# Pacing the expert row gathers: each of rows 20 to 28 waits for the row three ahead of it

## The chip, the cores and the metric

The kernel runs on all 8 cores of one Trainium2 chip. Each core computes 32 of the 256 tokens from its own copy of the inputs; the cores exchange nothing, but they read the same kind of traffic from the chip's memory at the same time. The metric is the device time in microseconds of the slowest core. Everything is float32.

## The reference

One decoder layer over x (1, 256, 1024). First a mixer sub-layer (block attention with 8 heads, a 4-head mLSTM, gates, an output projection), then the part that the change touches, an expert layer that retrieves single-neuron experts by product keys:

```
h = rms_norm(x, ffn_norm_w)
q = h @ peer_w_query                    # (256, 8 heads, 256)
s1, s2 = first half of q . keys_1, second half of q . keys_2       # 128 scores each
v1, i1 = top_k(s1, 16);  v2, i2 = top_k(s2, 16)
sc, ci = top_k(v1[:, None] + v2[None, :], 16)
expert = i1[ci // 16] * 128 + i2[ci % 16]      # one of 16384
g = softmax(sc)
out = sum over 8 heads, 16 experts of  g * gelu(w_down[expert] . h) * w_up[expert]
return x + out
```

w_down and w_up have 16384 rows of 1024 floats each. Every token and head picks its own 16 rows of both.

## The kernel before, in words

**Stages.** For most of the time the kernel streams weights. 19 chunks of 2 MB go through a ring in SBUF of 6 chunk slots (`ring`), issued by SP on its own DMA queue; TensorE, ScalarE, VectorE and POOL work them off into the mixer, the output projection and the expert queries. Then the same ring, seen as 12 slots of 8 KB per partition (`gring`, GRING = 12), takes the experts.

**Expert rows.** On a core, 32 tokens times 4 heads make the 128 partitions, and 2 head groups times 16 choices make GATHERS = 32 "rows", numbered i = 0 to 31. Row i is one gather: each of the 128 partitions fetches its own expert's down and up vector, 8 KB side by side, 1 MB in all. POOL issues it (line 351 of the profile) on the second DMA queue; its landing raises the semaphore `row<slot>` by 16, one for each of the 16 DMA engines. The last three rows (LAST = 29, so 29 to 31) are issued in nine pieces (line 354): the three down halves of 512 KB, the up halves of rows 29 and 30, and the up half of row 31 as four column pieces of 128 KB.

**What follows a row.** VectorE waits for the row, multiplies its down half by the token and sums (line 845), ScalarE applies gelu (line 471), VectorE spreads the weighted result (line 835), and TensorE multiplies it with the row's up half into an accumulator, 8 matmuls (line 1117), and raises `up_done`. After the last column pieces VectorE copies the result out in two halves (line 851) and SP stores it. A few matmuls on line 1123 (FILL) have no result; they keep TensorE busy.

**Order on POOL.** Before its issue, row i waits for `up_done` to reach i - 11, that is, for the slot to be free. The loop also runs through that wait for rows 29 to 31, so all nine pieces come after `up_done` has reached 20, row 19's matmuls. POOL does nothing else after the first row is issued.

Of the kernel before, what the change touches and what calls it, by code (L numbers as in the profile page):

```python
# [60 lines left out]
GRING = RING * CE // EXPERT  # L61
# [16 lines left out]
LAST = GATHERS - 3  # L78
# [5 lines left out]
PIECES += [("col%d" % j, GATHERS - 1, D + COLS * j, COLS) for j in range(GH)]  # L84
SPREADS = 3
FILL = {LAST - 3: (512,), LAST - 2: (512, 512), LAST - 1: (512,) * 5, LAST: (256,)}
GF = 32
GHALF = 64

# [8 lines left out]
def build(nc, a, out):  # L98
# [5 lines left out]
    def S(name):  # L104
        if name not in sems:
            sems[name] = keep.enter_context(nc.semaphore(name))
        return sems[name]
# [21 lines left out]
    with keep:  # L129
# [106 lines left out]
        def bank(name):  # L236
            return misc[:, MISC[name] % 2, :]
# [5 lines left out]
        def raw_unit(u):  # L243
            n = INDEX[KV_ORDER[u // 2]]
            return ring[:, n % RING, UE * (u % 2):UE * (u % 2) + UE]

        def by_pair(ap):
            return ap.rearrange("p (h t) -> p h t", h=4)
# [43 lines left out]
        @blk.gpsimd  # L292
        def _(pool):
            P = nc.gpsimd
            link = Link(pool, "pool_link")

            def lo(u):
                pool.wait_ge(S("w_hi"), u + 1)
                if u >= 2:
                    pool.wait_ge(S("unit_done"), u - 1)  # L300
                P.tensor_tensor(wlo[:, u % 2, 0:POOL_LO], raw_unit(u)[:, 0:POOL_LO], whi[:, u % 2, 0:POOL_LO].bitcast(f32),  # L301
                                ALU.subtract).then_inc(S("lo_pool"), 1)

            P.memset(eps[:], EPS).then_inc(S("eps_ready"), 1)
            P.memset(meanD[:], 1.0 / D).then_inc(S("ones_ready"), 1)
            P.memset(ones[:], 1.0).then_inc(S("ones_ready"), 1)
            P.memset(meanM[:], 1.0 / MD).then_inc(S("ones_ready"), 1)
            for i, blank in enumerate((1.0, 0.0)):
                P.memset(angles[:, i, :], blank).then_inc(S("angles_blank"), 1)
            P.memset(upk[:, :, 0:CONV - 1], 0.0).then_inc(S("pad_ready"), 1)  # L310
            lo(0)

            pool.wait_ge(S("x_squared"), 1)
            for n in (4, 2, 1):
                link(P.tensor_tensor(sq[:, 0:n], sq[:, 0:n], sq[:, n:2 * n], ALU.add))
            pool.sem_inc(S("x_sq_summed"), 1)
            lo(1)
            lo(2)
            lo(3)
            lo(4)  # L320
            pool.wait_ge(S("k_sigmoid"), 1)
            P.tensor_tensor(cvk, cvk, sgk, ALU.mult).then_inc(S("k_silu"), 1)
            pool.wait_ge(S("q_sigmoid"), 1)
            P.tensor_tensor(cvq[:], cvq[:], sgq[:], ALU.mult).then_inc(S("q_silu"), 1)
            for u in (5, 6, 7):
                lo(u)

            pool.wait_ge(S("rotary_weighted"), 2)
            pool.wait_ge(S("kv_taken"), 6)
            P.tensor_tensor(by_pair(kc), by_pair(kn), cosw.unsqueeze(1).broadcast_to([128, PAIRS, T]),  # L330
                            ALU.mult).then_inc(S("k_cos"), 1)

            pool.wait_ge(S("h2_ready"), 2)
            pool.wait_ge(S("r2_ready"), 1)
            r2 = rb2[:].unsqueeze(1).broadcast_to([128, KD, OWN])
            for j in range(GH):
                P.tensor_tensor(h2rep[:, :, j, :], h2, r2, ALU.mult).then_inc(S("h2_repeated"), 1)  # L337

            for i in range(GATHERS):
                grp, k = divmod(i, TOPK)  # L340
                slot = (i + EXPERT_SLOT0) % GRING
                if i % 8 == 0:
                    pool.wait_ge(S("experts_ready"), i // 8 + 1)
                if i == 0:
                    pool.wait_ge(S("own_done"), len(OWN_ORDER) - 2)
                if i == RING * 2 - 4:
                    pool.wait_ge(S("own_done"), len(OWN_ORDER))
                if i >= GRING:
                    pool.wait_ge(S("up_done"), i - GRING + 1)
                if i < LAST:  # L350
                    P.indirect_dma_start(gring[:, slot, :], None, a["experts"],  # L351
                                         bass.IndirectOffsetOnAxis(ap=expert[:, grp, k:k + 1], axis=0)).then_inc(S("row%d" % slot), 16)
            for col, (name, i, at, n) in enumerate(PIECES):
                P.indirect_dma_start(gring[:, (i + EXPERT_SLOT0) % GRING, at:at + n], None, a["experts"].rearrange("n (b d) -> (n b) d", d=n),  # L354
                                     bass.IndirectOffsetOnAxis(ap=last_rows[:, col:col + 1], axis=0)).then_inc(S("%s_of%d" % (name, i)), 16)
# [119 lines left out]
        def _(dve):  # L475
# [117 lines left out]
            src = own[:, 1, :]  # L593
            for r, at in ((rI, 0), (rLF, GF)):
                link.mark(V.tensor_copy(grow[:, r, :], src[at:at + MH, 0:T]))
            link.settle()
            for r, at in ((rI, GHALF), (rLF, GHALF + GF)):
                link.mark(V.tensor_tensor(grow[:, r, :], grow[:, r, :], src[at:at + MH, 0:T], ALU.add))
# [256 lines left out]
        def _(pe):  # L855
# [89 lines left out]
            for k in range(KD // 2):  # L945
                for half in range(2):
                    pe.wait_ge(S("x_weighted"), k + 1 + KD // 2 * half)
                    for i, at in enumerate((GHALF * half, GHALF * half + GF)):
                        kk = k + KD // 2 * half
# [156 lines left out]
            for i in range(GATHERS):  # L1106
# [13 lines left out]
                if i < GATHERS - 1:  # L1120
                    last.then_inc(S("up_done"), 1)
                for n in FILL.get(i, ()):
                    mm(bank("sc0")[:, 0:n], ident[:], xwf[:, 0:n], start=True, stop=True)  # L1123
# [3 lines left out]
EXPERT_SLOT0 = 2 * ((len(CHUNKS) - 1) % RING + 1)  # L1127
# [74 lines left out]
```

## Time and profile before

| | us |
|---|---|
| median of 3 runs | 239.4 (238.26 to 240.68) |
| the profiled execution | 238.56 |
| its span on the slowest core (core 1) | 236.7 |
| spans of all cores | 234.8 to 236.7 |
| VectorE busy, of the span | 61% |
| TensorE busy, of the span | 67% |
| POOL busy, of the span | 33% |
| the two DMA queues, share of 16 engines | 53.6% and 41.9% |

The span runs from the first to the last instruction of a core; 1.9 us of the execution's own time lie around it. Each core has 16 DMA engines, and "DMA share" is their mean busy share. "Idle before" is how long an engine did nothing ahead of an instruction, and the arrow names what ended that.

### The profile page before, as it was taken

Reading aid. Unit: us, or ns where it says so; the run is one execution under the profiler, and the core shown is the slowest. Engines: PE = TensorE matmul, PEld = TensorE weight load, DVE = VectorE, ACT = ScalarE, POOL = GpSimd, SP = SyncE. Lnnn points to the kernel's source line nnn. Section 1 sums busy time; section 2 is a strip of 40 time slices with the busy share of each in tenths; the row PEclk is TensorE's granted clock in tenths of the full one; section 3 lists DMA queues with packets and bytes.
Section 4 is the critical chain, followed back from the end, with each engine's and each line's share of the span. In section 5 each row is a group of like instructions: output and inputs, shape, how many; then the busy total and the mean of one; then the engine's idle time right before and its main releaser. Section 6 shows DMA issues by size and latency. Waiting matters only on the chain.

```text
span 236.7 us, 4525 instructions; the slowest of 8 cores (234.8 to 236.7 us)
## 1 busy us (share of the span) xinstructions
PE 158.5 (67%) x1866; PEld 108.0 (46%) x1866; DVE 143.3 (61%) x351; ACT 56.0 (24%) x108; POOL 78.5 (33%) x67
## 2 busy tenths in 40 slices
PE   0599899599999987978498461016656432342995
PEld 0179899599789876646367140001111000000231
DVE  1654899998589645333039406988888454555571
ACT  2490705419720322340001002031111000000010
POOL 2069422552800000000304716005688623870000
PEclk9999999889999999799957857555555555555699
DMA  6999999999999999999999999999999999999981
GB/s 185 303 325 339 320 346 335 346 341 349 334 331 357 327 339 336 313 324 342 331 346 305 334 316 332 339 343 335 336 353 346 339 331 324 349 352 328 321 288 31
DMA packets 11308, 76.17 MB, mean 322 GB/s; under 512 B 1360, under 2 KB 1648, under 8 KB 2456
## 3 DMA queue, kind: packets, MB, share of 16 engines
q1 hardware_dynamic: 6200, 42.32, 53.6%
q0 software_dynamic: 5088, 33.56, 41.9%
q8 instruction: 15, 0.25, 0.4%
q14 instruction: 5, 0.04, 0.0%
HBM read 75.74 MB, written 0.13 MB: 321 GB/s over the span
## 4 chain that ended last, share of the span: by engine, by line
DMA 35%; PE 34%; DVE 16%; issue 7%; POOL 4%; ACT 2%; SPq 1%; POOLq 0%; DVEq 0%; ACTq 0%
DMA ring<-in_experts,vm 21%; DMA mkbuf<-in_keysT 10%; PE kv L883 10%; PE own L931 5%; PE kv L885 5%; DMA ring<-in_weights 4%; PE kv L931 4%; DVE mkbuf L565 3%; DVE ring L845 3%; DVE wlo L483 2%; PE kv L1117 2%; POOL ring L351 2%; POOL ring L354 2%; PE kv L1097 2%; PE misc L1078 1%
## 5 line engine op out<-in xcount | busy, mean ns | idle before, releaser
L1117 PE MATMUL kv<-ring,vm 128*32 128x256 f32 x256 | 33.5, 600 | 47.7 <-DVE vm L835 46.6
L845 DVE SCALAR_TENSOR_TENSOR ring<-ring,xT 128x1024 f32<-128x1024 f32 x32 | 39.1, 1221 | 16.9 <-DMA ring<-in_experts,vm 16.9
L351 POOL DMA_INDIRECT ring<-in_experts,vm x29 | 34.1, 1177 | 37.9 <-PE kv L1117 18.3
L1117 PEld LDWEIGHTS kv<-ring,vm 128*32 128x32 f32 x256 | 7.5, 135 | 74.2 <-issue 72.1
L301 POOL TENSOR_TENSOR wlo<-ring,whi 128x704 fp32r<-128x704 f32 x8 | 16.3, 2043 | 28.7 <-ACT whi L374 16.6
L931 PE MATMUL own<-ring,hbuf 128*32 128x128 f32 x512 | 19.6, 306 | 5.2 <-issue 3.0
L471 ACT ACTIVATE vm<-vm 128x1 f32<-128x1 f32 x32 | 6.5, 203 | 67.1 <-DVE ring L845 67.1
L931 PEld LDWEIGHTS own<-ring,hbuf 128*32 128x32 f32 x512 | 16.3, 123 | 8.9 <-issue 6.4
L337 POOL TENSOR_TENSOR xT<-hbuf,rb 128x256 f32<-128x256 f32 x4 | 2.8, 725 | 50.4 <-DVEq L740 50.4
L483 DVE TENSOR_TENSOR wlo<-ring,whi 128x1344 fp32r<-128x1344 f32 x8 | 16.5, 2065 | 4.4 <-ACT whi L374 3.5
L835 DVE TENSOR_SCALAR vm<-pack,vm 128x32 f32<-128x32 f32 x32 | 13.2, 414 | 8.7 <-ACT vm L471 8.4
L374 ACT ACTIVATE whi<-ring 128x2048 fp32r<-128x2048 f32 x7 | 13.4, 1912 | 10.6 <-PE kv L885 5.6
L931 PE MATMUL kv<-ring,hbuf 128*32 128x128 f32 x256 | 12.1, 303 | 5.7 <-issue 5.3
L354 POOL DMA_INDIRECT ring<-in_experts,vm x9 | 11.5, 1281 | 10.1 <-PE kv L1117 7.9
L931 PEld LDWEIGHTS kv<-ring,hbuf 128*32 128x32 f32 x256 | 8.8, 121 | 8.3 <-issue 8.1
L883 PE MATMUL kv<-xhi,whi 128*128 128x256 f32 x64 | 10.2, 304 | 3.2 <-DVE vm L512 2.6
L883 PEld LDWEIGHTS kv<-xhi,whi 128*128 128x128 f32 x64 | 9.1, 208 | 4.1 <-DVE vm L512 2.8
L383 ACT ACTIVATE nat<-own 128x128 f32<-128x128 f32 (+1 forms) x10 | 2.9, 293 | 29.4 <-PE own L931 17.8
L883 PE MATMUL kv<-xlo,whi 128*128 128x256 f32 x64 | 9.7, 299 | 0.0
L950 PE MATMUL own<-xw,pack 128*4 128x256 f32 x32 | 4.0, 573 | 8.5 <-DVE xw L523 8.5
L1123 PE MATMUL misc<-xw,ident 128*128 128x512 f32 (+1 forms) x18 | 9.6, 660 | 0.0
L885 PE MATMUL kv<-whi,xhi 128*128 128x256 f32 x64 | 9.3, 288 | 0.0
(227 smaller groups left out, 264.8 us busy)
## 6 DMA issues: line engine op xcount, KB each, us to landing
ring<-in_weights SPq DMA_DIRECT2D x38, 1024.0 KB, 21.3
xT<-in_xT SPq DMA_DIRECT2D x1, 1024.0 KB, 6.7
mkbuf<-in_keysT SPq DMA_DIRECT2D x1, 1024.0 KB, 23.6
ring<-in_experts,vm POOLq DMA_INDIRECT x38, 24.0
out<-nat SPq DMA_DIRECT2D x2, 64.0 KB, 2.0
pack<-in_pack SPq DMA_DIRECT2D x1, 127.0 KB, 2.7
angles<-in_angles SPq DMA_DIRECT2D x2, 32.0 KB, 20.8
smask<-in_smask SPq DMA_DIRECT2D x1, 32.0 KB, 20.1
```

The costliest lines, as they stand in the source:

```text
L301: P.tensor_tensor(wlo[:, u % 2, 0:POOL_LO], raw_unit(u)[:, 0:POOL_LO], whi[:, u % 2, 0:POOL_LO].bitcast(f32), ALU.subtract).then_inc(S("lo ...
L351: P.indirect_dma_start(gring[:, slot, :], None, a["experts"], bass.IndirectOffsetOnAxis(ap=expert[:, grp, k:k + 1], axis=0)).then_inc(S("r ...
L354: P.indirect_dma_start(gring[:, (i + EXPERT_SLOT0) % GRING, at:at + n], None, a["experts"].rearrange("n (b d) -> (n b) d", d=n), bass.Indi ...
L374: A(whi[:, u % 2, :], raw_unit(u), ACT.Copy).then_inc(S("w_hi"), 1)
L483: V.tensor_tensor(wlo[:, u % 2, POOL_LO:], raw_unit(u)[:, POOL_LO:], whi[:, u % 2, POOL_LO:].bitcast(f32), ALU.subtract).then_inc(S("lo_dv ...
L835: V.tensor_scalar(spread[:, i % SPREADS, :], const("sel"), acted[:, i:i + 1], g[:, grp, k:k + 1], ALU.mult, ALU.mult).then_inc(S("spread"), 1)
L845: V.scalar_tensor_tensor(out=down, in0=down, scalar=1.0, in1=xrep, op0=ALU.mult, op1=ALU.mult, accum_out=dots[:, i:i + 1]).then_inc(S("dot ...
L883: last = mm(dst, w[:, k, at], x[:, k, :], **f)
L885: last = mm(dst, x[:, k, at], w[:, k, :], **f)
L931: last = mm(own_place(o)[OWN * t:OWN * t + OWN, at], x, w[:, k, t], start=k == 0 and i == 0, stop=k == slices - 1 and i == len(acts) - 1)
L1117: last = mm(acc[OWN * j:OWN * j + OWN, :], spread[:, i % SPREADS, :], gring[:, slot, at:at + COLS], start=False, stop=i == GATHERS - 1)
L1123: mm(bank("sc0")[:, 0:n], ident[:], xwf[:, 0:n], start=True, stop=True)
```

## The change

In the loop that issues the rows, POOL gets one more wait for each of rows 20 to 28: it waits until row i - 3 has landed on all 16 DMA engines (the semaphore of that row's slot at its full count). From row 20 on at most three whole rows are thus on the queue at once. The nine pieces of rows 29 to 31 get no such wait of their own; they follow as soon as row 28 is issued and the slot waits, which stay as they are, are met. Nothing else changes: the same bytes, the same order, the same instructions on the other engines.

```diff
 FILL = {LAST - 3: (512,), LAST - 2: (512, 512), LAST - 1: (512,) * 5, LAST: (256,)}
+PACED = 20
 GF = 32
...
                 if i >= GRING:
                     pool.wait_ge(S("up_done"), i - GRING + 1)
+                if PACED <= i < LAST:
+                    pool.wait_ge(S("row%d" % ((i - 3 + EXPERT_SLOT0) % GRING)), 16 * ((i - 3) // GRING + 1))
                 if i < LAST:
                     P.indirect_dma_start(gring[:, slot, :], None, a["experts"],
```

## Rows read from the trace of the kernel before

**Rows 1.** The page: span, DMA share by slice, rate

```profile
span 236.7 us, 4525 instructions; the slowest of 8 cores (234.8 to 236.7 us)
...
DMA  6999999999999999999999999999999999999981
GB/s 185 303 325 339 320 346 335 346 341 349 334 331 357 327 339 336 313 324 342 331 346 305 334 316 332 339 343 335 336 353 346 339 331 324 349 352 328 321 288 31
```

**Rows 2.** Chain that ended last: start us, us, what

```profile
203.78 26.76 DMA ring<-in_experts,vm
...
233.82 0.43 DVE nat L851
```

**Rows 3.** DVE in time, from 188 us: start, us, line; idle before, releaser

```profile
188.76 1.23 DVE L845 SCALAR_TENSOR_TENSOR ring<-ring,xT 128x1024 f32<-128x1024 f32 x1 [1.06 <-DMA ring<-in_experts,vm]
...
191.50 1.23 DVE L845 SCALAR_TENSOR_TENSOR ring<-ring,xT 128x1024 f32<-128x1024 f32 x1 [0.70 <-DMA ring<-in_experts,vm]
...
213.63 1.23 DVE L845 SCALAR_TENSOR_TENSOR ring<-ring,xT 128x1024 f32<-128x1024 f32 x1 [1.47 <-DMA ring<-in_experts,vm]
...
222.90 1.23 DVE L845 SCALAR_TENSOR_TENSOR ring<-ring,xT 128x1024 f32<-128x1024 f32 x1 [1.20 <-DMA ring<-in_experts,vm]
...
229.30 1.23 DVE L845 SCALAR_TENSOR_TENSOR ring<-ring,xT 128x1024 f32<-128x1024 f32 x1
```

**Rows 4.** POOL in time: the issues of rows 0, 20, 27, 28, and of pieces

```profile
127.19 1.12 POOL L351 DMA_INDIRECT ring<-in_experts,vm  x1 [8.40 <-DVE vm L761]
...
174.26 1.44 POOL L351 DMA_INDIRECT ring<-in_experts,vm  x1 [0.27 <-issue]
...
185.77 1.92 POOL L351 DMA_INDIRECT ring<-in_experts,vm  x1 [0.32 <-PE kv L1117]
189.22 1.58 POOL L351 DMA_INDIRECT ring<-in_experts,vm  x1 [1.53 <-PE kv L1117]
198.71 1.82 POOL L354 DMA_INDIRECT ring<-in_experts,vm  x1 [7.91 <-PE kv L1117]
200.79 0.94 POOL L354 DMA_INDIRECT ring<-in_experts,vm  x1 [0.27 <-issue]
...
211.07 1.32 POOL L354 DMA_INDIRECT ring<-in_experts,vm  x1 [0.27 <-issue]
```

**Rows 5.** Stages of core 1: PE, PEld, DVE, ACT, POOL; clock, DMA share, GB/s

```profile
198.00:210.00 12.00, 3.75 (x32) 0.92 (x32) 6.84 (x12) 0.81 (x4) 9.41 (x8) 0.50 0.98 337
...
229.00:229.50 0.50, 0.50 (x2) 0.19 (x1) 0.44 (x2) 0.02 (x1) 0.00 (x0) 1.00 0.91 352
229.50:230.00 0.50, 0.50 (x2) 0.00 (x0) 0.50 (x1) 0.00 (x0) 0.00 (x0) 1.00 0.66 246
230.00:230.50 0.50, 0.14 (x1) 0.00 (x0) 0.50 (x2) 0.00 (x0) 0.00 (x0) 1.00 0.33 131
230.50:231.00 0.50, 0.41 (x8) 0.16 (x8) 0.23 (x3) 0.20 (x1) 0.00 (x0) 1.00 0.18 74
...
232.00:232.50 0.50, 0.50 (x9) 0.18 (x2) 0.00 (x0) 0.00 (x0) 0.00 (x0) 1.00 0.06 25
232.50:233.00 0.50, 0.50 (x5) 0.28 (x4) 0.00 (x0) 0.00 (x0) 0.00 (x0) 1.00 0.02 8
```

**Rows 6.** The same view where the weight queue ends and row 0 starts

```profile
128.50:129.00 0.50, 0.45 (x15) 0.20 (x4) 0.47 (x2) 0.00 (x0) 0.42 (x1) 1.00 0.55 229
129.00:129.50 0.50, 0.19 (x4) 0.14 (x3) 0.47 (x3) 0.00 (x0) 0.50 (x1) 1.00 1.48 279
129.50:130.00 0.50, 0.23 (x4) 0.00 (x0) 0.47 (x2) 0.00 (x0) 0.23 (x2) 1.00 0.76 180
130.00:130.50 0.50, 0.40 (x4) 0.26 (x5) 0.47 (x3) 0.00 (x0) 0.50 (x1) 1.00 0.52 164
```

**Rows 7.** PE weight loads in time: the last two column pieces

```profile
232.84 0.14 PEld L1117 LDWEIGHTS kv<-ring,vm 128*32 128x32 f32 x2 [0.20 <-DMA ring<-in_experts,vm]
233.16 0.14 PEld L1117 LDWEIGHTS kv<-ring,vm 128*32 128x32 f32 x2 [0.18 <-DMA ring<-in_experts,vm]
```

## The prediction

> **What bounds the kernel now.** I read the page first. The DMA engines are at 9 tenths or more from the second slice to the last but two, at some 340 GB/s [rows 1]; no compute engine is above 67% of the span. The chain of waits agrees: it ends with a DMA of 26.8 us, issued at 203.8 and landed at 230.5, a few matmuls, and the copy of the result at 233.8 [rows 2]. So the question for any edit here is whether it alters when the last bytes land.
>
> VectorE's order of time tells the landings, because it waits for each of these rows: row 17 at 188.8, row 18 at 191.5, row 25 at 213.6, row 28 at 222.9 [rows 3]. That is (222.90 - 188.76) / 11 = 3.10 us a row, or 1.05 MB / 3.10 us = 338 GB/s, the rate of the stage [rows 5]. Each row's work on VectorE is 1.2 us [rows 3]; compute follows the queue at ease.
>
> POOL is far ahead of that. Row 20 is issued at 174.3, row 28 at 189.2 [rows 4]; row 28 lands 33.7 us later, so up to eleven rows stand in the queue. The pieces are issued between 198.7 and 212.4 and land behind row 28, the last down half by 229.3 [rows 3]; the wait for `up_done` of row 19 sets their start.
>
> The tail shows the 16 DMA engines apart. The DMA share is 0.91 at 229.0, 0.66 at 229.5, 0.33, 0.18, then 0.06 to 232.5 and 0.02 after [rows 5]. 0.06 is one engine in sixteen. So the first engines are done at about 229.2, most by 230.5, and a single one works until about 232.6: a lead of 3.4 us from first to last.
>
> **The change, step by step.** It removes nothing and adds nine waits on POOL. Behind each of them only the later issues are queued, POOL does nothing else; VectorE and TensorE wait for those rows. No byte, order or size changes. What moves:
>
> Rows 20 to 28. Row 20 now waits for row 17, 188.8 in place of 174.3, 14.5 us later; row 28 waits for row 25, 213.6 in place of 189.2, 24.4 us later. The slot waits were met long before that. Whether this costs time depends on what is still queued at that moment. On the engine that is last with row i - 3 there are two whole rows, 2 x 3.10 = 6.2 us of work. Against it stands the round trip, worked out as four terms:
> - from the last packet to the seen landing: share 0.02 in 232.5 to 233.0 [rows 5], and the last weight load released by a DMA at 233.16 [rows 7], so 0.2 to 0.7 us; I take 0.7.
> - the wait ends and the issue starts: an estimate of 0.1 us, the size of the small gaps in those orders of time.
> - the issue on POOL: 0.94 us alone, 1.44 to 1.92 in the rows that start while VectorE is at line 845, the longest being row 27's [rows 4]. The same landing now releases both, so every paced issue has that company; I take 1.9.
> - from the issue's end to the first packets: row 0 was issued from 127.19 to 128.31 [rows 4]; the share had sunk to 0.55 by 129.0 and jumps after [rows 6]: 0.7 us.
>
> Sum 3.4 us. The slowest engine keeps 6.2 - 3.4 = 2.8 us of queued work and never runs dry. The fastest, 3.4 us ahead, has 6.2 - 3.4 - 3.4 = -0.6 us: it may idle 0.6 us in a row, and that eats its own lead. An engine that is ahead costs nothing by idling; the end is set by the last. Effect on the path: 0, with bounds of -2.1 and +5.4 us, from the rivals below. I take 0, as the 2.8 us is over four fifths of the whole round trip.
>
> Pieces. They start after row 28's issue: 213.63 + 0.1 + 1.9 + 0.27 (the usual gap) = 215.9, instead of 198.7, 17.2 us later. The nine took 13.7 us, 198.71 to 211.07 + 1.32 [rows 4], 1.52 each with the gap. They would end at 229.6, their last packets could flow at 230.3. The slowest engine needs the last column piece's packets only about 0.39 us before its landing at 233.16 less 0.4, so at 232.4: 2.1 us of cover. The down half of row 29 is wanted when row 28 is through, 222.9 on the last engine, 219.5 on the first, and can flow from 215.9 + 1.8 + 0.7 = 218.4. Cost 0 on the path.
>
> The nine waits themselves I estimate at under 0.1 us each, the size of the same small gaps, under 1 us in all and behind 2.8 us of cover. Where the cover is gone, each would count in full.
>
> The Trainium skill, "DMA: Bandwidth & Descriptors", section "Anatomy of one DMA", speaks against this change: it gives a DMA a fixed cost of about 2.0 us, most of it the receipt of the last write before the semaphore moves. The landing here is seen at most 0.7 us after the last packet, so the trace doesn't bear it out. By the page's figure in place of mine the fastest engines would run dry by 1.9 us a row and the slowest would still have 1.5 us left, which makes rival B likelier and the forecast no different.
>
> **The rivals.** A, the engines are evened out, faster. If engines that are ahead idle, the one behind may get more of the memory's rate, and the tail closes. Adding the shares from 229.0 on: 0.5 x (0.91 + 0.66 + 0.33 + 0.18 + 3 x 0.06 + 0.02) = 1.14 us of full work, so an even finish would be at 230.1 rather than 232.6, 2.5 us earlier. But the last piece can't flow before 230.3 by the sum above, and needs 0.4 us and up to 0.4 for the landing: 231.1 against 233.16, so at most 2.1. For it: the stage runs at one rate and the shares are near 1. Against it: only the fastest few engines would ever idle, 0.6 us in 3.1, and the lead of 3.4 us is barely above what the pacing allows. I put it at -1.6: 237.8 us.
> The same page, section "Latency and other measured facts", says that DMA engines 7 and 15 are usually slower, with the place of the descriptor rings as a guess at the cause. The single last engine of the tail agrees with one slow engine; by that rule it would stay slow whatever the others do, and A would give nothing.
>
> B, the queues run dry, slower. Which engine is ahead may change from row to row: one held back 0.6 us in a row then isn't there to be ahead in the next, and the loss is handed on. If each of nine rows passes all of it on, 9 x 0.6 = 5.4 us; half of it, 2.7 us, is the price I give: 242.1 us. A restart is not free: around row 0 the rate fell to 229, 279, 180 and 164 GB/s against 337, (108 + 58 + 157 + 173) x 0.5 / 337 = 0.7 us lost [rows 5, 6]. It decides from where the round trip exceeds 6.2 us less the lead of the engines concerned: 2.8 us for the fastest, against my 3.4, but 6.2 for the slowest. For it: the fastest are beyond that point. Against: the end is the slowest's.
>
> C, the pieces' issue becomes the end, slower. It decides from (232.4 - 0.7 - 215.9) / 9 = 1.76 us a piece, against 1.52 now. If each took the longest, 1.82 + 0.27 [rows 4], nine take 18.8 us and end at 234.7, flow from 235.4, land by 236.2: +3.0 us. Half of that, +1.5: 240.9 us. Long and short pieces (1.82, 0.94) alternate as line 845 comes and goes; its cadence stays at 3.1 us a row, so I hold to 1.52.
>
> D, the waits don't bind. By the rows they do, by 14.5 to 24.4 us; it would need landings some 15 us earlier. It gives 239.4 too.
>
> **How the numbers follow.** The sum is the profiled execution's 238.56 + 0 = 238.6. It lies 0.8 below the median of the three runs, 239.4, and inside their spread; I predict on the median: 239.4, and the rivals above are given so. Chances: forecast 0.54 (within 1 us or so), A 0.18, B 0.14, C 0.12, D 0.02. Range: 237.3 to 242.0, which leaves out the lower quarter of A (0.05) and the upper parts of B and C (0.08 and 0.03). Faster by over 1%, which is about what a measurement of this kernel can tell from no change, means under 237.0: half of A and 0.04 of the forecast's own spread, 0.13. Slower by over 1%, above 241.8: 0.09 of B, 0.07 of C, 0.04 of the forecast, 0.20. Within: 0.67.
>
> **What the profile after would show.** POOL issues rows 20 to 28 every 3.1 us from about 188.8, each some 1.9 us long, released by a DMA; the first piece at about 215.9 and the last one's issue done at about 229.6. VectorE's line 845 starts stay at 3.1 us distance. The DMA share of 186 to 222 stays at 0.97 or more: lower, with rows further apart, is B. In the tail the shares fall more steeply if A holds, and the last landing comes before 232; if C holds, the share drops before the last piece is issued. I would be wrong if the rate itself depends on how many rows are queued, which no row here shows.

## The result: 0.46% slower, where no change was forecast

| | us |
|---|---|
| kernel before, median of 42 runs | 239.32 (238.26 to 240.76) |
| changed kernel, median of 42 runs | 240.38 (238.66 to 241.88) |
| ratio changed / before | 1.0046, 95% interval 1.0031 to 1.0060 |
| its profiled execution: spans of the cores | 235.4 to 237.4 |

The time lies inside the range and inside 1%, yet the kernel is slower by 1.1 us, clear of noise, and the sum had said 0. The profiled executions are both below their medians, 238.56 and 239.22, so what the traces can show of the difference is 0.7 us. Line numbers of the changed kernel are three higher from the new wait on: 848 is VectorE's product (845 before), 354 and 357 are the row and the piece issues.

The page of the changed kernel, the lines that answer to [rows 1]; it is core 4's, 0.1 us shorter than the slowest:

```profile
span 237.3 us, 4533 instructions; the slowest of 8 cores (235.4 to 237.4 us)
...
DMA  6999999999999999999999999999999999999992
GB/s 137 302 327 337 337 330 338 338 342 337 336 356 336 333 347 320 326 311 337 338 351 347 351 308 318 348 334 340 344 338 337 334 319 320 313 330 333 329 316 64
```

Slices 33 to 35, from 190 to 208 us, where the pacing begins, move 319, 320 and 313 GB/s; before they were 331, 324 and 349. The DMA line says 9 tenths throughout: the busy share alone hides it.

POOL of the slowest core (core 3) in time, to set beside [rows 4]:

```profile
172.48 1.44 POOL L354 DMA_INDIRECT ring<-in_experts,vm  x1 [0.27 <-issue]
189.31 1.30 POOL L354 DMA_INDIRECT ring<-in_experts,vm  x1 [15.39 <-PE kv L1120]
192.86 1.30 POOL L354 DMA_INDIRECT ring<-in_experts,vm  x1 [2.26 <-DMA ring<-in_experts,vm]
...
214.55 1.30 POOL L354 DMA_INDIRECT ring<-in_experts,vm  x1 [1.65 <-PE kv L1120]
216.12 0.94 POOL L357 DMA_INDIRECT ring<-in_experts,vm  x1 [0.27 <-issue]
...
229.36 1.44 POOL L357 DMA_INDIRECT ring<-in_experts,vm  x1 [0.27 <-issue]
```

The waits bind as they should: row 20 at 189.3, row 28 at 214.6, the first piece at 216.1, the last one's issue done at 230.8. VectorE on the same core, rows 17, 18, 21, 22 and 25:

```profile
188.57 1.23 DVE L848 SCALAR_TENSOR_TENSOR ring<-ring,xT 128x1024 f32<-128x1024 f32 x1 [1.11 <-DMA ring<-in_experts,vm]
192.12 1.23 DVE L848 SCALAR_TENSOR_TENSOR ring<-ring,xT 128x1024 f32<-128x1024 f32 x1 [1.51 <-DMA ring<-in_experts,vm]
...
201.68 1.22 DVE L848 SCALAR_TENSOR_TENSOR ring<-ring,xT 128x1024 f32<-128x1024 f32 x1 [2.18 <-DMA ring<-in_experts,vm]
204.18 1.22 DVE L848 SCALAR_TENSOR_TENSOR ring<-ring,xT 128x1024 f32<-128x1024 f32 x1 [0.46 <-DMA ring<-in_experts,vm]
...
213.82 1.23 DVE L848 SCALAR_TENSOR_TENSOR ring<-ring,xT 128x1024 f32<-128x1024 f32 x1 [0.91 <-DMA ring<-in_experts,vm]
```

VectorE starts on row 17 at 188.57 and POOL issues row 20 at 189.31: 0.74 us from the landing, which releases both, to the issue, not 0.1. Row 21 lands 4.2 us after row 20 (197.5). The stages of that core and its tail:

```profile
186.00:198.00 12.00, 4.32 (x32) 0.92 (x32) 7.03 (x13) 0.81 (x4) 3.89 (x3) 0.50 0.94 308
198.00:210.00 12.00, 3.77 (x32) 0.92 (x32) 6.54 (x12) 0.81 (x4) 5.16 (x4) 0.50 1.01 317
210.00:222.00 12.00, 5.69 (x34) 1.19 (x26) 6.87 (x12) 0.81 (x4) 7.67 (x6) 0.50 0.98 330
...
231.50:232.00 0.50, 0.50 (x6) 0.16 (x8) 0.00 (x0) 0.00 (x0) 0.00 (x0) 1.00 0.71 205
```

The rate in the paced stages is 308, 317 and 330 GB/s; core 1 of the kernel before had 337 [rows 5]. In the tail 0.71 of the engines are still busy at 231.5, where before it was 0.06 [rows 5]: they now finish together, and later.

The trace also has the 16 landings of every row, one for each DMA engine, though not which engine it was; "first", "median" and "last" are places in that order. Averaged over the 8 cores of one profiled execution each, counted from the median engine's landing of row 16 (us):

```
               row 28 lands on engine         last column piece
               first   median   last  spread   median   last
before         36.12   37.69   39.55   3.4     47.08   49.21
changed        38.36   38.92   39.74   1.4     48.87   49.98
pace_to25      39.32   39.99   41.22   1.9     49.69   51.41
once20         37.53   38.14   39.53   2.0     47.66   49.35
last_three     38.13   38.71   39.39   1.3     48.89   50.68
dot4           36.50   37.32   38.92   2.4     47.41   49.19
depth4         36.44   37.42   40.08   3.6     47.37   49.92
dot3           39.21   39.63   40.53   1.3     49.88   50.98
depth2         46.80   47.14   47.65   0.9     57.48   58.81
late_pieces    36.43   37.79   39.96   3.5     47.71   49.87
later_pieces   35.77   37.27   39.19   3.4     52.05   52.66
```

The two first lines hold most of the story. The pacing did close the engines up, from 3.4 us to 1.4 us, but from the front: by row 28 the first engine lost 2.2 us, the median one 1.2, and the last one gained nothing. The loss comes where the pacing begins: the median engine's distance from row to row was 3.39, 3.47, 3.41, 3.25 for rows 20 to 23 (before 3.21, 3.28, 3.15, 2.88: 1.0 us less in all), and then 3.19 on average to row 28 (before 3.12). Single executions scatter by about 0.7 us in the last column (late_pieces and depth4 against the ratios below), so that column is read with the ratios. The runs other than the first two come from three more sets of executions, each with the kernel before beside it: its median was 242.6 us beside pace_to25, late_pieces, depth4 and depth2, 238.9 beside dot3, dot4, last_three and once20, 239.9 beside depth1 and later_pieces. Lines of one set compare best.

The packets in the trace say how much of the loss is engines that stand still. Over the first 42 us of that count, as a mean of the 8 cores, the 16 engines together were without a packet for this much of the time, and moved this much data, given as the us that it takes at 338 GB/s:

```
              no packet   data moved
before          0.44        41.31
changed         0.75        40.31
dot4            0.48        41.41
once20          0.81        40.85
last_three      1.12        40.15
depth4          0.51        41.23
late_pieces     0.41        41.13
pace_to25       1.04        39.24
dot3            1.27        39.33
depth2          8.04        33.28
```

In the change 0.3 us are standing engines and 1.0 us of data is missing. The rest is packets that take longer on engines that count as busy: between 4 and 40 us of the count a packet of 8 KB took 0.386 us on average before and 0.396 in the change.

### The profile page after: what moved, and what is told of

The parts are those of the page before. It is cut to its first block, busy times and chain, and to the rows that moved or that the text cites. A ratio compares the mean times of both kernels' runs of the same rounds, so it can differ in the third digit from the quotient of the medians.

```text
span 237.3 us, 4533 instructions; the slowest of 8 cores (235.4 to 237.4 us)
## 1 busy us (share of the span) xinstructions
PE 151.4 (64%) x1866; PEld 103.0 (43%) x1866; DVE 145.2 (61%) x351; ACT 56.0 (24%) x108; POOL 77.5 (33%) x67
## 4 chain that ended last, share of the span: by engine, by line
DMA 40%; PE 30%; DVE 16%; issue 6%; ACT 3%; POOL 3%; POOLq 1%; SPq 0%; DVEq 0%; ACTq 0%
DMA ring<-in_experts,vm 23%; DMA ring<-in_weights 17%; PE kv L886 9%; PE kv L888 5%; PE own L934 4%; PE kv L934 3%; DVE mkbuf L568 3%; DVE ring L848 3%; DVE wlo L486 2%; PE kv L1120 2%; POOL ring L354 2%; POOL ring L357 1%; ACT whi L398 1%; ACT whi L377 1%; PE misc L1027 1%
## 5 line engine op out<-in xcount | busy, mean ns | idle before, releaser
L354 POOL DMA_INDIRECT ring<-in_experts,vm x29 | 32.7, 1126 | 63.5 <-DMA ring<-in_experts,vm 28.7
L302 POOL TENSOR_TENSOR wlo<-ring,whi 128x704 fp32r<-128x704 f32 x8 | 16.8, 2102 | 28.4 <-ACT whi L377 15.8
L934 PE MATMUL own<-ring,hbuf 128*32 128x128 f32 x512 | 17.5, 290 | 6.5 <-issue 4.1
L934 PEld LDWEIGHTS own<-ring,hbuf 128*32 128x32 f32 x512 | 15.0, 116 | 9.3 <-issue 6.6
L486 DVE TENSOR_TENSOR wlo<-ring,whi 128x1344 fp32r<-128x1344 f32 x8 | 15.2, 1898 | 4.1 <-ACT whi L377 3.5
L934 PE MATMUL kv<-ring,hbuf 128*32 128x128 f32 x256 | 10.0, 310 | 5.3 <-DMA ring<-in_weights 4.9
L357 POOL DMA_INDIRECT ring<-in_experts,vm x9 | 11.5, 1277 | 2.7 <-issue 2.7
L886 PE MATMUL kv<-xhi,whi 128*128 128x256 f32 x64 | 9.4, 287 | 2.7 <-DVE vm L515 2.4
L886 PEld LDWEIGHTS kv<-xhi,whi 128*128 128x128 f32 x64 | 8.3, 191 | 3.5 <-DVE vm L515 2.6
L888 PE MATMUL kv<-whi,xlo 128*128 128x256 f32 x64 | 9.0, 283 | 0.0
L886 PE MATMUL kv<-xlo,whi 128*128 128x256 f32 x64 | 9.0, 283 | 0.0
```

The lines of the kernel that those rows point to most:

```text
L486: V.tensor_tensor(wlo[:, u % 2, POOL_LO:], raw_unit(u)[:, POOL_LO:], whi[:, u % 2, POOL_LO:].bitcast(f32), ALU.subtract).then_inc(S("lo_dv ...
L886: last = mm(dst, w[:, k, at], x[:, k, :], **f)
L888: last = mm(dst, x[:, k, at], w[:, k, :], **f)
L934: last = mm(own_place(o)[OWN * t:OWN * t + OWN, at], x, w[:, k, t], start=k == 0 and i == 0, stop=k == slices - 1 and i == len(acts) - 1)
```

## The experiments

Three theories were set against each other. **L**: the pieces are issued too late and set the end. **Q**: a short queue costs rate. **R**, sharper, came after the first four runs: engines that lead run dry when only two rows are queued, and what they don't fetch isn't made up by the others; either once, until the leads are gone, or in each paced row. All diffs are against the changed kernel unless said otherwise; ratios are to the kernel before, run beside them.

**pace_to25.** Rows 26 to 28 free again.

```diff
-                if PACED <= i < LAST:
+                if PACED <= i < LAST - 3:
```

> Rows 20 to 25 paced three deep as in the change, rows 26 to 28 issued freely, so the pieces are issued some 8 us earlier. Theory L (late pieces: the end of the changed kernel is set by the issue of the last pieces, whose data lands at the soonest 1.6 us after the issue ends): the loss is gone, ratio to before 0.997 to 1.001. Theory Q (a short queue costs rate: with two to three rows queued the stage moves 323 GB/s instead of 335): six of nine paced rows keep two thirds of the loss, ratio 1.002 to 1.005, rows 20 to 25 some 3.2 us apart.

Measured 1.0052 (1.0026 to 1.0078). The pieces come earlier than in the change, by 4 to 5 us on average rather than 8, the last one lands 5.6 us or more after its issue's end on every core, and the loss is all there: against L. The interval still holds two thirds of the change's loss (1.0031), so this run doesn't tell a price per row from one that is paid once.

**late_pieces.** Against the kernel before.

```diff
+            pool.wait_ge(S("row%d" % ((LAST - 4 + EXPERT_SLOT0) % GRING)), 16 * ((LAST - 4) // GRING + 1))
             for col, (name, i, at, n) in enumerate(PIECES):
```

> The kernel before, rows unpaced, with one wait added: the first piece waits for the landing of row 25, so the nine pieces are issued from about 214 as in the change and the rows keep their deep queue. Theory L: slower like the change, ratio 1.003 to 1.006, the last pieces landing together 1.6 us after the last issue. Theory Q: no change, ratio 0.998 to 1.002.

Measured 0.9986 (0.9960 to 1.0012). Late pieces alone cost nothing here, so L doesn't explain the loss. But the run stops just short of the change: counted from row 16 its last issue ends at 45.0 us on average, the change's at 46.4. In the change the last piece lands on the first engine 1.6 or 1.7 us after that end on 6 of 8 cores, and on the median engine after 1.7 to 2.0 us on five of them; no piece in these runs lands sooner than 1.4 us. Most engines there had nothing else left, as I read it, and waited for the issue. On core 2 even the last engine follows within 1.9 us. Its last issue, and the weight load that the last landing releases:

```profile
230.01 1.41 POOL L357 DMA_INDIRECT ring<-in_experts,vm  x1 [0.30 <-issue]
```

```profile
233.39 0.14 PEld L1120 LDWEIGHTS kv<-ring,vm 128*32 128x32 f32 x2 [0.18 <-DMA ring<-in_experts,vm]
```

A small part of the change's loss can therefore be L's. No run separates it; pace_to25 and once20 have their loss without it.

**depth4** and **depth2.** The wait is for row i - 4, and for row i - 2.

```diff
-                    pool.wait_ge(S("row%d" % ((i - 3 + EXPERT_SLOT0) % GRING)), 16 * ((i - 3) // GRING + 1))
+                    pool.wait_ge(S("row%d" % ((i - 4 + EXPERT_SLOT0) % GRING)), 16 * ((i - 4) // GRING + 1))
```

> Rows 20 to 28 wait for the row four in front. Theory Q: three rows are queued at each issue instead of two, the landing times of rows 20 to 28 return to 3.1 us, ratio 0.998 to 1.001, the engines' spread wider than the 1.3 us of the change. Theory L: the pieces start 3.1 us earlier, so also most of the loss is gone; the two are told apart by the row intervals and by the other runs.

> Rows 20 to 28 wait for the row two in front: only one row, 3.1 us, is queued against a round trip of 3.4 us. Theory Q: every engine runs dry in every row, rows some 3.5 to 4.0 us apart, ratio 1.02 to 1.04. Theory L: the pieces come 3.1 us later, ratio about 1.01, rows still 3.1 to 3.2 us apart.

Measured 0.9997 (0.9972 to 1.0022) and 1.042 (1.0378 to 1.0461). One row more in the queue and the loss is gone, with nine waits still there, so the waits themselves are free; the spread of 3.6 us is then untouched as well. With one row less, row 20 comes 6.0 us after row 19 on the median engine and the rows after it some 4.0 us apart; the ratio is just above what was expected. The stages of depth2's slowest core show open gaps, where the changed kernel's had 0.94 or more:

```profile
198.00:210.00 12.00, 4.33 (x32) 0.90 (x32) 5.31 (x9) 0.61 (x3) 3.90 (x3) 0.50 0.84 262
210.00:222.00 12.00, 2.30 (x20) 0.62 (x24) 5.30 (x9) 0.61 (x3) 3.87 (x3) 0.50 0.75 264
```

**dot3** and **dot4.** POOL waits for VectorE's product of row i - 3, or i - 4: depths in between.

```diff
-                    pool.wait_ge(S("row%d" % ((i - 3 + EXPERT_SLOT0) % GRING)), 16 * ((i - 3) // GRING + 1))
+                    pool.wait_ge(S("dot"), i - 2)      # dot3;  dot4: i - 3
```

> Rows 20 to 28 wait for VectorE's product of row i - 3 (1.3 us after its landing) instead of the landing: the same depth of three, the issue 1.3 us later. Run depth2 put the round trip from landing to landing of the next data at 4.8 us, not 3.4, so the slowest engine keeps 6.2 - 4.8 - 1.3 = 0.1 us of queue. Theory R (round trip mis-sized, engines that lead run dry, bytes not made up): more than the change costs, ratio 1.008 to 1.015, rows 3.2 to 3.4 us apart. Theory L (pieces issued late): 1.3 us later, ratio 1.005 to 1.007. Theory of the prediction (3.4 us, slowest keeps 1.5 us): ratio 1.004 to 1.006.

> Rows 20 to 28 wait for VectorE's product of row i - 4: the issue comes 1.8 us earlier than in the change. Theory R: the slowest engine keeps 9.3 - 4.8 - 1.3 = 3.2 us, about the lead of the fastest, so hardly an engine runs dry: ratio 0.999 to 1.002, spread still near 3 us. If the loss grew with being paced at all, whatever the depth, it would stay at 1.004 to 1.006.

Measured 1.0116 (1.0075 to 1.0157) and 1.0002 (0.9976 to 1.0027), both as R has it; dot4 kept a spread of 2.7 to 3.1 us up to row 27. VectorE at row 17 and POOL at row 20 in dot3:

```profile
188.37 1.23 DVE L848 SCALAR_TENSOR_TENSOR ring<-ring,xT 128x1024 f32<-128x1024 f32 x1 [1.11 <-DMA ring<-in_experts,vm]
```

```profile
190.38 0.94 POOL L354 DMA_INDIRECT ring<-in_experts,vm  x1 [23.73 <-DVE ring L848]
```

The issue starts 2.01 us after VectorE does, where the change has 0.74, so 1.3 later; but it takes 0.94 us, not 1.30, and ends only 0.9 later. By how much earlier or later than in the change the issue ends, the ratios line up: 3.1 us earlier 0.9997, 2.2 earlier 1.0002, the change 1.0046, 0.9 later 1.0116, 3.1 later 1.042. In dot3 the last piece's first landing is at 1.5 or 1.6 us after its issue's end on all 8 cores, so L has a share of its 1.0116 too.

**last_three** and **once20.** Only rows 26 to 28 wait; only row 20 waits.

```diff
-PACED = 20
+PACED = 26                             # last_three
...
-                if PACED <= i < LAST:
+                if i == PACED:         # once20, PACED = 20
```

> Only rows 26 to 28 wait for the row three in front. Theory R, once (the engines that lead lose their lead in the first paced rows and then keep in step): three rows are enough for the whole loss, ratio 1.003 to 1.006. Theory R, each row (every paced row costs): a third of the change, ratio 1.001 to 1.002.

> Only row 20 waits for row 17; rows 21 to 28 follow freely, 1.6 us apart, so the queue fills up again. Theory R, once: the leads are lost at row 20 only in part (its step 3.4 instead of 3.2 us), the rest is kept, ratio 1.001 to 1.003, and the narrower spread stays. Theory R, each row: ratio 1.000 to 1.001.

Measured 1.0038 (1.0012 to 1.0064) and 1.0033 (1.0010 to 1.0056): by the ratios three waits, and even a single one, cost most of what nine cost. The intervals reach down to what "each row" foresaw, so the ratios alone don't decide; the landings do so for three waits: against dot4, the run of their set without a loss, the median engine is 1.4 us late at row 28 in last_three and 0.8 in once20. The change's nine waits cost it 1.2 us against the kernel before. Three waits cost about what nine do, one wait a part of it, which speaks for R, once, until the leads are gone. The sizes are rough: pace_to25, in an execution 1.0 us above its median, has the median engine at least 2.2 us late and the last 1.1 against depth4 and late_pieces. VectorE on last_three's slowest core, rows 23 to 28:

```profile
206.05 1.23 DVE L848 SCALAR_TENSOR_TENSOR ring<-ring,xT 128x1024 f32<-128x1024 f32 x1 [1.20 <-DMA ring<-in_experts,vm]
210.49 1.23 DVE L848 SCALAR_TENSOR_TENSOR ring<-ring,xT 128x1024 f32<-128x1024 f32 x1 [2.40 <-DMA ring<-in_experts,vm]
212.97 1.23 DVE L848 SCALAR_TENSOR_TENSOR ring<-ring,xT 128x1024 f32<-128x1024 f32 x1 [0.44 <-DMA ring<-in_experts,vm]
215.43 1.23 DVE L848 SCALAR_TENSOR_TENSOR ring<-ring,xT 128x1024 f32<-128x1024 f32 x1 [0.41 <-DMA ring<-in_experts,vm]
218.18 1.23 DVE L848 SCALAR_TENSOR_TENSOR ring<-ring,xT 128x1024 f32<-128x1024 f32 x1 [0.95 <-DMA ring<-in_experts,vm]
221.93 1.23 DVE L848 SCALAR_TENSOR_TENSOR ring<-ring,xT 128x1024 f32<-128x1024 f32 x1 [1.71 <-DMA ring<-in_experts,vm]
```

VectorE starts when the last engine has landed. Rows 26 and 27 come 2.5 and 2.8 us after the one ahead, faster than 3.1, and row 28 then takes 3.8. Rows 24 and 25 of this core, 4.4 and 2.5, scatter as much, so the mean of the eight cores is the better witness: 2.84, 2.73 and 3.60 for the last engine. The other runs agree. Where pacing from row 20 costs time (the change, pace_to25, once20, dot3, depth2, depth1), the last engine's row 19 comes 2.5 to 2.8 us after row 18, in the other six traces 2.9 to 3.4. While leaders idle, the last engines do speed up.

**depth1.** The wait is for row i - 1, so the queue is empty at each issue and the loop can be seen bare.

> Rows 20 to 28 wait for the row just in front, so the queue is empty at every issue, and the distance of two rows is one full loop: notice, issue, first data, one row's transfer, landing. With the sum of the prediction (3.4 us around a transfer of 2.5 to 3.1 us, the faster if nobody else queues) rows lie 5.9 to 6.5 us apart; with the 4.8 us read from depth2, 7.3 to 7.9 us apart. The ratio follows: nine rows times 2.8 to 3.4 us or 4.2 to 4.8 us, 1.10 to 1.13 or 1.16 to 1.18.

Measured 1.1562 (1.1537 to 1.1588); rows 6.7 us apart, between the two. On its slowest core, VectorE and POOL, then the windows with the DMA share next to last; a packet counts whole in the window in which it starts:

```profile
204.45 1.23 DVE L848 SCALAR_TENSOR_TENSOR ring<-ring,xT 128x1024 f32<-128x1024 f32 x1 [6.60 <-DMA ring<-in_experts,vm]
...
211.18 1.22 DVE L848 SCALAR_TENSOR_TENSOR ring<-ring,xT 128x1024 f32<-128x1024 f32 x1 [4.69 <-DMA ring<-in_experts,vm]
```

```profile
205.19 1.30 POOL L354 DMA_INDIRECT ring<-in_experts,vm  x1 [7.34 <-DMA ring<-in_experts,vm]
```

```profile
202.00:202.50 0.50, 0.00 (x0) 0.00 (x0) 0.00 (x0) 0.00 (x0) 0.00 (x0) 0.50 1.04 426
202.50:203.00 0.50, 0.00 (x0) 0.00 (x0) 0.00 (x0) 0.00 (x0) 0.00 (x0) 0.50 0.17 66
203.00:203.50 0.50, 0.00 (x0) 0.00 (x0) 0.00 (x0) 0.00 (x0) 0.00 (x0) 0.50 0.11 16
203.50:204.00 0.50, 0.00 (x0) 0.00 (x0) 0.00 (x0) 0.00 (x0) 0.00 (x0) 0.50 0.00 0
...
206.50:207.00 0.50, 0.36 (x4) 0.23 (x8) 0.00 (x0) 0.00 (x0) 0.00 (x0) 0.50 0.00 0
207.00:207.50 0.50, 0.50 (x8) 0.00 (x0) 0.00 (x0) 0.00 (x0) 0.00 (x0) 0.50 0.92 164
```

In finer windows:

```profile
203.05:203.10 0.05, 0.00 (x0) 0.00 (x0) 0.00 (x0) 0.00 (x0) 0.00 (x0) 0.50 1.07 164
...
207.00:207.15 0.15, 0.15 (x8) 0.00 (x0) 0.00 (x0) 0.00 (x0) 0.00 (x0) 0.50 0.00 0
207.15:207.20 0.05, 0.05 (x8) 0.00 (x0) 0.00 (x0) 0.00 (x0) 0.00 (x0) 0.50 0.90 164
```

Most engines end by 203.0. The share of 1.07 in 203.05 to 203.10 is one packet of 8 KB, which lasts 1.07 x 16 x 0.05 = 0.86 us and ends the row at 203.94. The landing comes at 204.43 and VectorE starts at 204.45; the issue runs from 205.19 to 206.49, and data flow from 207.19. So: last packet to landing 0.5 us, landing to issue 0.76, issue 1.30, issue to data 0.7, a round trip of 3.2 us. Over rows 20 to 27 on all 8 cores the medians are 0.34 (0.29 to 0.48), 0.76, 1.30 and 0.70, in all 3.1 us to the first engine's data and 3.8 to the sixteenth's. The row alone then takes 3.6 us from its first packet to its last.

**later_pieces.** As late_pieces, the wait is for row 27 (LAST - 2 in place of LAST - 4).

> As late_pieces, but the first piece waits for the landing of row 27, 6.2 us later than row 25's, so the pieces are issued from about 220.7 to 234.4. Theory L past its point of decision: the last data can land at the soonest 1.6 us after the last issue, 236.0 against 233.2 in the kernel before, ratio 1.010 to 1.014. It shows what the late issue costs once it does decide, while late_pieces at 0.9986 showed that at the change's own time it doesn't.

Measured 1.0173 (1.0158 to 1.0189), more than expected: the engines run dry before the first piece as well. On its slowest core:

```profile
220.00:222.00 2.00, 1.89 (x9) 0.73 (x10) 0.73 (x1) 0.00 (x0) 0.00 (x0) 0.50 0.35 147
222.00:224.00 2.00, 1.74 (x10) 0.23 (x8) 1.32 (x4) 0.20 (x1) 1.70 (x2) 0.50 0.05 20
```

So a late issue of pieces has its price. It begins between late_pieces, whose last issue ends at 45.0 us on average, and later_pieces with 50.2; the change with 46.4 lies at the edge.

## Why the forecast was wrong, step by step

- **The queue bounds the kernel, compute follows.** Right: VectorE's product stayed at 1.2 us while rows came 3.1 us and more apart.
- **The waits bind at 188.8 to 213.6, pieces from 215.9 to 229.6.** Right for the start, 189.3 and 216.1 on the slowest core; the last piece's issue ended 1.2 us later than foreseen, at 230.8.
- **The failed step: "An engine that is ahead costs nothing by idling; the end is set by the last. Effect on the path: 0."** The leaders did run dry, as foreseen, but this isn't free. The first engine lost 2.2 us and the median one 1.2 by row 28, and the time grew by 1.1 us; one single wait was enough for 1.0033. The others took over a part of it for a moment and gave it back: in the change the last engine gained 0.7 us in rows 19 and 20 (2.76 and 2.74 us a row, before 3.10 and 3.09) and lost as much in rows 21 to 24 (3.19, 3.29, 3.47, 3.25, before 3.33, 2.97, 3.19, 3.04). A lead is bytes already fetched. In the kernel before it is given back in the tail, where the leaders finish and the last ones go on; once idled away, it has to be fetched later, with 0.71 of the engines still busy at 231.5. That the last engine draws on a shared rate in that way is my reading of the landings; no run isolates it.
- **Standing engines are a part of the loss only.** They are 0.3 of the 1.0 us of missing data in the change and, against dot4 of the same set, 0.3 of 0.6 in once20 and 0.6 of 1.3 in last_three. The rest went in slower packets on busy engines. The prediction ended with "I would be wrong if the rate itself depends on how many rows are queued", and that is what the series of depths shows; what slows the packets stays open.
- **The round trip of 3.4 us** was close to the 3.1 measured in depth1, by luck, as errors in its terms cancel: landing 0.34 where I took 0.7, landing to issue 0.76 where I took 0.1, issue 1.30 where I took 1.9, data after 0.70 where I took 0.7. It also holds for the first engine only; the sixteenth has data 0.7 us later. Under load it doesn't explain the spread that is left: 1.4 us in the change would follow from a loop of 4.8, as 6.2 - 4.8, but dot3, whose issue ends 0.9 us later, left 1.3 and not 0.5. The Trainium skill ("DMA: Bandwidth & Descriptors", "Anatomy of one DMA") gives a fixed cost of about 2.0 us, most of it the write's receipt. The size agrees roughly with depth1 if the issue itself is counted (1.30 + 0.70 + 0.34 = 2.3 us), the share of the receipt doesn't: the landing came 0.3 to 0.5 us after the last packet. So the prediction was right not to put 2.0 us in the landing term.
- **Pieces, cost 0.** Not shown. late_pieces had no cost, but its last issue ended some 1.5 us earlier than the change's. In the change the median engine follows the last issue at once on five of eight cores. The 2.1 us of cover were worked out for the last engine alone, the same step as above. **Rival C** may thus have a small part in the loss; past its point it was real (later_pieces).
- **Rival A, evened engines.** They were evened, and it gave nothing: the spread closed from the front, and while the pieces ran it opened again to 3.1 us at row 31's down half (4.5 before).
- **Rival B, dry queues.** Its direction and its signs came true, the share of 0.94 and rows further apart, with a size of 1.1 us rather than 2.7, since, as far as the runs tell, most is paid in the first few paced rows and not nine times. Its working, that the lead passes from engine to engine, no trace shows. I gave it 0.14 because the end is the slowest engine's, and that is the step that fell.

**Open:** what makes packets slower with a short queue; why depth2 needs 4.0 us a row when depth1's loop of 6.7 us with two rows in it would give 3.4; how much of the change's loss is the pieces'; and whether the last engine is always the same one. No version beat the kernel before; depth4 and dot4 equal it.

## What to carry to other kernels

In a transfer-bound stage ask what each DMA engine still has queued, not what the last one has: here a wait on the landing of all engines came some 3 us after the first engine was through, and a single such wait with too short a queue cost 0.33% (0.10 to 0.56). Keep a queue deeper than the round trip plus the spread (here 3.1 to 3.8 + 3.4 us, which three queued rows of 3.1 us cover and two don't). A DMA busy share near 1 doesn't exclude a loss of several per cent: 1.01 went with 317 GB/s in the change and 0.98 with 337 before. The GB/s and the distance of landings show it. And work out the cover of a late issue for the median engine as well as for the last.

## What the runs showed of the hardware

- The landing of a 1 MB row is seen 0.3 to 0.5 us after its last packet, and POOL starts an issue 0.76 us after the landing that it waits for. On an empty queue the row's first packet starts 0.7 us after the issue's end, and the row lands 6.0 us after the start of its issue (205.19 to 211.18), 5.7 at the earliest (depth1).
- An issue right after such a wait takes 1.30 us beside VectorE's line 848, and 0.94 us right after it (dot3, dot4). Issues without such a wait take 0.93 to 1.97 us.
- A spread of 3.4 us between the 16 engines neither grows nor shrinks over 12 rows of a full queue (3.2 to 3.5 us in rows 17 to 28 of the kernel before); a single dry moment halves it and it is still 2.0 us eight rows later (once20).
- The last piece, 128 KB, lands at the soonest 1.4 to 1.7 us after the end of its issue (later_pieces, dot3 and the change).
